# Gate and up products of the experts with inner features as rows and tokens as columns, in an fp32 model of two blocks

## The diff under test

The new function `by_features` makes the weights the stationary operand: for each of four groups of 128 inner features it accumulates eight matmuls of 128 token columns into a quarter of the bank. The gated product in `sg` then has inner features on partitions and goes into the down product as it is. The transposes to the bank `AT` and the copies to `aT` are dropped from the loop; the conditional part behind it is unchanged. Silu of e now waits for the down product of e-2, which reads the same buffer. Elsewhere the diff gives signals other names.

```diff
-                GATE, UP, AT, XT, Y = 2, 3, 4, (0, 1), (6, 7)
+                GATE, UP, XT, Y = 2, 3, (0, 1), (6, 7)
...
+                def by_features(bank, w):
+                    for j in range(4):
+                        ins = mm_acc(PS[:, bank, j * P:(j + 1) * P],
+                                     [(w[:, k, j * P:(j + 1) * P], xT[:, k, :]) for k in range(KT)])
+                    return ins
...
-                            mm_acc(PS[:, GATE, :], [(xT[:, k, :], W[0][n][:, k, :]) for k in range(KT)]).then_inc(
-                                *gate_mm.up((L, e)))
-                        if e:
-                            T.wait_ge(*acted.at((L, e - 1)))
-                            if e >= 2:
-                                T.wait_ge(*aT_got.at((L, e - 2)))
-                            for j in range(4):
-                                ins = T.transpose(PS[:, AT, j * P:(j + 1) * P], sg[1 - n][:, j * P:(j + 1) * P], ident[:])
-                            ins.then_inc(*a_turned.up((L, e - 1)))
+                            by_features(GATE, W[0][n]).then_inc(*gate_mm.up((L, e)))
...
-                            mm_acc(PS[:, UP, :], [(xT[:, k, :], W[1][n][:, k, :]) for k in range(KT)]).then_inc(
-                                *up_mm.up((L, e)))
+                            by_features(UP, W[1][n]).then_inc(*up_mm.up((L, e)))
...
-                            T.wait_ge(*aT_got.at((L, e - 1)))
+                            T.wait_ge(*acted.at((L, e - 1)))
                             T.wait_ge(*w_in[2][1 - n].at((L, e - 1)))
                             for c in range(2):
                                 if e >= 2:
                                     T.wait_ge(*(y_s if c else y_v).at((L, e - 2)))
-                                mm_acc(PS[:, Y[c], :], [(aT[:, j * P:(j + 1) * P],
+                                mm_acc(PS[:, Y[c], :], [(sg[1 - n][:, j * P:(j + 1) * P],
                                                          W[2][1 - n][:, j, c * 512:c * 512 + 512])
                                                         for j in range(4)]).then_inc(*down_mm.up((L, e - 1, c)))
...
                             if e >= 2:
-                                S.wait_ge(*a_turned.at((L, e - 2)))
+                                S.wait_ge(*down_mm.at((L, e - 2, 1)))
                             S.activation(sg[n], PS[:, GATE, :], ACT.Silu).then_inc(*silued.up((L, e)))
-                        if 1 <= e <= NEXP:
-                            S.wait_ge(*a_turned.at((L, e - 1)))
-                            if e >= 2:
-                                S.wait_ge(*down_mm.at((L, e - 2, 1)))
-                            S.copy(aT[:], PS[:, AT, :]).then_inc(*aT_got.up((L, e - 1)))
```

More of the change, by code:

```diff
@@ L243, in later_loads @@
                 Q.dma_start(y_dram[b * P:(b + 1) * P, :], OT[:, 0, :]).then_inc(*zeroed.up())
-        f_sumsq, f_rstd, f_rows = sig("first_sumsq"), sig("first_rstd"), sig("first_rows")
-        f_turned, f_copied_v, f_copied_s = sig("first_turned"), sig("first_copied_v"), sig("first_copied_s")
+        f_sumsq, f_rstd, f_rows = sig("first.sumsq"), sig("first.rstd"), sig("first.normed")
+        f_turned, f_copied_v, f_copied_s = sig("first.turned"), sig("first.copied_v"), sig("first.copied_s")
         class FirstNorm:
@@ L627, in gate_project_norm @@
                     c_rows = memT[:].rearrange("p k c -> p (k c)").rearrange("p (t d) -> p t d", d=D)
-                    c_rstd, c_normed, c_turned = sig("out.c_rstd"), sig("out.c_normed"), sig("out.c_turned")
                 def sync():
@@ L667, in turn_context @@
                 def turn_context(t):
-                    T.wait_ge(*c_normed.at((name, t)))
+                    T.wait_ge(*normed.at((name, "ctx", t)))
                     for g in range(2):
@@ L674, in turn_context @@
                                               c_rows[:, t, (4 * g + k) * P:(4 * g + k + 1) * P], ident[:])
-                        ins.then_inc(*c_turned.up((name, t, g)))
+                        ins.then_inc(*n_turned.up((name, "ctx", t, g)))
                 def turn_rest():
@@ L739, in scalar @@
                         S.wait_ge(*c_in.at("c"))
-                        root(0, [X[:, t, :] for t in range(CT)], 32, 34, c_rstd.up(name), OT[:, 0, :])
+                        root(0, [X[:, t, :] for t in range(CT)], 32, 34, rstd.up((name, "ctx")), OT[:, 0, :])
                     for i, n in enumerate(tiles):
@@ L757, in copy_context @@
                 def copy_context(t):
-                    S.wait_ge(*c_turned.at((name, t, 1)))
+                    S.wait_ge(*n_turned.at((name, "ctx", t, 1)))
                     S.copy(hT[:, 4:8, t * P:(t + 1) * P], PS[:, 1, :].rearrange("p (j c) -> p j c", j=4)).then_inc(
@@ L762, in v_copy_context @@
                 def v_copy_context(t):
-                    V.wait_ge(*c_turned.at((name, t, 0)))
+                    V.wait_ge(*n_turned.at((name, "ctx", t, 0)))
                     V.tensor_copy(hT[:, 0:4, t * P:(t + 1) * P], PS[:, 0, :].rearrange("p (j c) -> p j c", j=4)).then_inc(
@@ L794, in vector @@
                         V.wait_ge(*gains_done.last())
-                        V.wait_ge(*c_rstd.at(name))
+                        V.wait_ge(*rstd.at((name, "ctx")))
                         for t in range(CT):
-                            modulate(c_rows[:, t, :], X[:, t, :], 40 + t, cg[1], cg[2], c_normed.up((name, t)))
+                            modulate(c_rows[:, t, :], X[:, t, :], 40 + t, cg[1], cg[2], normed.up((name, "ctx", t)))
                     for i, n in enumerate(tiles):
@@ L866, in gla @@
                 z_mm, q_mm, k_mm, v_mm = sig("gla_z_mm"), sig("gla.q_mm"), sig("gla.k_mm"), sig("gla.v_mm")
-                ko_turned, A_mm, dS_mm, o_mm = sig("gla.turned"), sig("gla_A_mm"), sig("gla_dS_mm"), sig("gla_o_mm")
+                ko_turned, A_mm, dS_mm, o_mm = sig("gla.turned"), sig("gla.scores"), sig("gla_dS_mm"), sig("gla.valued")
                 v_got, u_got, l_got, decay = sig("gla.v_s"), sig("gla_u"), sig("gla_l"), sig("gla_decay")
@@ L871, in gla @@
                 q_got, k_got, ko_got = sig("gla_q"), sig("gla.k_v"), sig("gla_ko")
-                qz_got, koz_got, A_got = sig("gla_qz"), sig("gla_koz"), sig("gla_A")
+                qz_got, koz_got, A_got = sig("gla_qz"), sig("gla_koz"), sig("gla.scores_biased")
                 state, normed = sig("gla_state"), sig("gla.normed")
@@ L2544, in project_and_mix @@
                                                  sig("moe.gated"))
-                a_turned, aT_got, down_mm = sig("moe_a_turned"), sig("moe_aT"), sig("moe.proj_mm")
+                down_mm = sig("moe.proj_mm")
                 y_v, y_s = sig("moe_y_v"), sig("moe_y_s")
```

## The computation

```python
def run_block(args):
    xb, e = args          # a block of tokens [rows, 1024] and its expert
    return (jax.nn.silu(xb @ w_gate[e]) * (xb @ w_up[e])) @ w_down[e]
    # w_gate[e], w_up[e]: 1024 x 512;  w_down[e]: 512 x 1024
...
y = lax.map(run_block, (x_buf, blk_e)).reshape(total, d)
return jnp.zeros((n, d), h.dtype).at[tok_sorted].add(y[dest] * w_sorted[:, None].astype(h.dtype))
```

## Where the time went without the edit

| | |
|---|---|
| time, median of 3 | 3936.6 us (3931.32 to 3937.73) |
| profiled execution's own time | 3939.0 us |
| span of its profile | 3937.2 us |
| mean granted TensorE clock | 0.946 |
| busy: TensorE matmuls, weight loads | 3603.4 us (92%), 2077.1 us (53%) |
| busy: VectorE, ScalarE, GpSimd | 934.8 us (24%), 881.2 us (22%), 102.2 us (3%) |
| DMA traffic | 661.11 MB, mean 168 GB/s |

### Its profile

How to read it: one execution, slowest core, us unless ns; L and a number is a source line. 1 busy time by engine, 2 the same in 40 slices (tenths; PEclk the granted TensorE clock), 3 DMA queues, 4 the chain that set the end, 5 groups by cost and what they waited for, 6 DMA issues and landing times. The chain is left out here.

```text
span 3937.2 us, 36139 instructions
## 1 busy us (share of the span) xinstructions
PE 3603.4 (92%) x14580; PEld 2077.1 (53%) x14580; DVE 934.8 (24%) x1827; ACT 881.2 (22%) x1714; POOL 102.2 (3%) x108
## 2 busy tenths in 40 slices
PE   7998998998998997897999999958999879999995
PEld 5654655555544665655444444435667444444442
DVE  3312222121131442333201010043444321101012
ACT  3312111112142443531011111042333211010102
POOL 0000000000000000000000000010000000000000
PEclk9999999999999998997999999957999889999997
DMA  6131344445300000042899999631110469999993
GB/s 204 52 97 32 95 125 131 137 138 181 141 21 9 12 5 20 1 159 102 320 336 373 337 335 336 235 97 48 33 33 17 148 252 335 347 334 337 333 337 132
DMA packets 278380, 661.11 MB, mean 168 GB/s; under 512 B 37214, under 2 KB 189406, under 8 KB 261758
## 3 DMA queue, kind: packets, MB, share of 16 engines
q1 hardware_dynamic: 265470, 614.63, 45.1%
q0 software_dynamic: 12736, 44.06, 3.0%
HBM read 609.00 MB, written 46.91 MB: 167 GB/s over the span
## 5 line engine op out<-in xcount | busy, mean ns | idle before, releaser
L205 PE MATMUL PS<-W,hT 128*128 128x512 f32 x2240 | 989.4, 595 | 11.1 <-DMA W<-in_ab_w_out 5.6
L205 PEld LDWEIGHTS PS<-W,hT 128*128 128x128 f32 x2240 | 422.2, 191 | 517.2 <-issue 510.6
L205 PE MATMUL PS<-W,e_aT 128*128 128x512 f32 x1024 | 450.3, 592 | 1.5 <-ACT e_aT L2641 1.5
L205 PE MATMUL PS<-hT,WB 128*128 128x512 f32 (+2 forms) x864 | 365.1, 581 | 17.9 <-DMA sinT<-in_c_dil_sin 6.3
L205 PEld LDWEIGHTS PS<-W,e_aT 128*128 128x128 f32 x1024 | 189.9, 190 | 217.2 <-issue 215.2
L2661 DVE TENSOR_TENSOR hT<-hT,PS 128x512 f32<-128x512 f32 x64 | 44.0, 688 | 1079.6 <-PE PS L205 1079.6
L205 PEld LDWEIGHTS PS<-hT,WB 128*128 128x128 f32 (+1 forms) x864 | 163.5, 192 | 215.4 <-issue 182.2
L2551 POOL DMA_INDIRECT hT<-h_dram,idx x64 | 60.7, 949 | 3594.3 <-DVE idx L2419 2410.6
L205 PE MATMUL PS<-hT,ws 128*128 128x384 f32 (+1 forms) x384 | 142.4, 528 | 8.5 <-DMA ws<-in_na_w_in 8.5
L205 PEld LDWEIGHTS PS<-WB,hT 128*128 128x128 f32 x1248 | 140.8, 192 | 7.8 <-issue 7.2
L205 PE MATMUL PS<-WB,hT 128*128 128x128 f32 x1248 | 141.9, 275 | 0.0
(11 more groups left out here) (409 smaller groups left out, 4048.2 us busy)
## 6 DMA issues: line engine op xcount, KB each, us to landing
W<-in_moe_w_gate SPq DMA_DIRECT2D x64, 2048.0 KB, 9.2
W<-in_moe_w_up SPq DMA_DIRECT2D x64, 2048.0 KB, 8.7
W<-in_moe_w_down SPq DMA_DIRECT2D x64, 2048.0 KB, 9.5
y_dram<-hT SPq DMA_DIRECT2D x64, 512.0 KB, 9.7
WB<-in_w_in_b SPq DMA_DIRECT2D x56, 512.0 KB, 6.1
OT<-in_w_ada SPq DMA_DIRECT2D x24, 1024.0 KB, 5.2
hT<-in_w_ada SPq DMA_DIRECT2D x24, 1024.0 KB, 7.9
ws<-in_na_w_in SPq DMA_DIRECT2D x24, 512.0 KB, 5.5
```

What stands on the lines that cost most here:

```text
L205: ins = T.matmul(out_ap, a, b, start=j == 0, stop=j == n - 1)
```

## Timing with the edit

About level: a run takes 0.2% more time than it did.

The changed kernel takes 3942.59 us against 3933.63 us, medians of 20 runs each; the ratio is 1.002, with a 95% interval from 1.0013 to 1.0027, so 5 to 11 us more. Its profiled execution has a span of 3943.4 us, 6.2 us above that of before.

What follows compares the result with a forecast made beforehand. The prediction took TensorE to bound both expert loops, so each term counts in full: 35.8 us added less 29.3 us given back, net +6.5 us, giving 3943 us within a range of 3935 to 3952 us.

Steps and rivals of the forecast that it cites:

- the new waits: Expert loops: activations before the last product, that product before the next silu; claimed to end several microseconds before TensorE arrives.
- What was given back: Expert loops: transposes gone, 0.43 us per expert, and the copy exposed behind each layer's last expert, 1.33 us; 29.3 us.
- What was added: Gate and up as 32 matmuls of 128 columns: 0.28 us more per product, two in 64 experts, 35.8 us.
- another stage: The first block, whose 192 records equal three products and take 21.44 us, or 7.15 us each.
- The strongest way to a slower time: Expert loops: doubled weight-load traffic no longer hides at DMA 0.92; 7.4 us per product, adding 32 us, ending near 3975 us.
- the limit of such records: First block's 128-column records: weight loads limit that stretch and nearly hide, at 7.15 us per product.

## Looking back

### Why the prediction was right

**Main cause.** The kernel is slower because gate and up, with weights as the stationary operand and 128 token columns, cost more on TensorE's path than dropping the activations' transposes and copies gives back. With the new form alone, transposes kept, the time was 3972.9 us against 3933.34 us: 39.6 us more. With the transposes and copies dropped and the products left as they were, it was 3904.09 us: 29.2 us less. The sum of the two is +10.3 us; the whole change measured +9.0 us (ratio 1.002, interval 1.0013 to 1.0027).

**What bounds the loop.** The prediction put everything on TensorE, since it filled the expert loop at full clock with DMA at 0.92. This held on both sides: an expert's period (from one expert's TensorE work to the same point of the next one's) was 21.92 us before, 22.04 us with the change, 22.48 us with the form alone and 21.48 us with the transposes alone dropped, and TensorE was busy for 400 of 400 us in each. Even at the shortest period the transfers followed (345 GB/s, busy for 0.93). So no saving was lost to the weights' transfers, none of the new waits left TensorE idle in that stretch, and each term counted in full.

**What was given back.** It was sized at 0.43 us of transposes per expert and 1.33 us behind each layer's last, 29.3 us in all. The run without them gave 29.2 us.

**What was added.** A product was sized from another stage, where records of the same shape ran back to back at full clock: 7.15 us instead of 6.87 us. In the loop it took 7.145 us. The strongest way to a slower time that the prediction named, 7.4 us per product because the weight loads no longer hide beside a DMA share of 0.92, did not come about; its 7.4 us was a guess that no row gave, and it spoke of doubled loads where a product has 64 instead of 16. The new form alone, transposes kept, cost 39.6 us instead of 35.8 us, with an interval of 31 to 45 us.

**Why narrow matmuls cost more, and still fewer columns don't help.** The prediction called the weight loads the limit of such records. With only 64 of the 128 token columns in gate and up, the two products took 14.24 us instead of 14.29 us in the steady loop. A record with 128 columns starts 14.29 / 128 = 0.112 us after the one before, one with 64 columns 0.111 us. So the columns don't set the step there. Before, a load had 512 columns (6.87 / 16 = 0.429 us) to hide behind, and the records of weight loads showed 0.24 us of idle time ahead of nearly each, as in the first of these lines. In the changed kernel, the second line, the loads fill the stretch of gate and up:

```profile
3322.03 0.19 PEld L205 LDWEIGHTS PS<-W,hT 128*128 128x128 f32 x1 [0.24 <-issue]
...
3319.47 14.26 PEld L205 LDWEIGHTS PS<-hT,W 128*128 128x128 f32 x127 [0.24 <-issue]
```

By the rate of the old form, 128 columns would take a quarter of 0.429 us, 0.107 us as an estimate, so at 128 columns the columns and the step of 0.112 us are already close together, and the price is only the difference. That it is the loads that hold the step at 0.11 us fits all this, but is not shown apart from another fixed cost of a record, since no run changed the size of a load. The Trainium skill's page "TensorE: Matmul & The Clock Gate", section "LDWEIGHTS (loading the stationary operand)", gives a weight load as its columns divided by 1.2, in ns, which is 107 ns for 128 columns as an estimate; the trace's step of 0.111 to 0.112 us agrees within 5%, at full clock. At half clock the step was 0.214 us with 64 columns, twice that figure, and there the measurement decides. The Trainium skill's page "Perfetto Trace Analysis", section "Optimizing Tensor Performance", says that larger matmuls are more efficient than smaller ones when they are possible; here the smaller form costs 7.145 / 6.87, 4% per product.

**The remainder.** Forecast was +6.5 us, measured +9.0 us with an interval of 5 to 11 us, so the forecast lies inside it. That the forecast of 3943 us lies within half a microsecond of the measured 3942.59 us is luck: it started from a median of three runs of the kernel before, 3936.6 us, which was 3 us above the median of twenty, and its net was 2.5 us too small. With the measured 7.145 us per product the sum is 2 x 64 x 0.275 - 29.3 = 5.9 us. A term that the prediction did not have is the clock: in the second layer's expert 1 it fell to its half level for about 3 us, and gate and up took 16.02 us instead of 14.29 us, 1.7 us more. The profile of the new form alone shows the same there (8.88 us for the gate product instead of 7.14 us); the kernel before and the one with the transposes dropped and the products as before do not. So it came with the new form in the profiles at hand, one of each kernel; why, and whether in every execution, is open.

### What to carry to other kernels

When operands are swapped to save a transpose, count the weight loads as well as the columns: the same multiplications in four times as many 128-column matmuls cost 4% more here, and for the two products of an expert that is 0.55 us, more than the 0.44 us of the four transposes. Take the step of a shape from a stretch where records of that shape run back to back at full clock, start to start, never from the mean duration (276 ns here for a step of 112 ns). When a small net is the difference of two terms, run each term alone, since only that tells a cancellation from two terms that are nothing.

### What the runs showed of the hardware that was not expected

Narrower products left the clock low for longer. In one run gate and up of the changed kernel took only the first 64 of the 128 token columns, with the same weight loads. At the start of both loops TensorE came out of a stretch at 0.50 (1.2 GHz); with 128 columns per load the mean clock from 1855 to 1900 us was 0.90, with 64 columns it was 0.54, although TensorE's matmuls covered 43.09 of the 45 us. With 64 columns it was back at 1.00 for good only within the first down product, whose matmuls have 512 columns. This cost about 24 us per layer, and made the kernel with less work in its products the slowest of all, at 3991.13 us. In the full form, too, the clock fell to 0.50 for about 3 us in one expert, behind 2.03 us of idle time that left it at 1.00 in the kernel before.
